# Weighing the pick on VectorE, with norms by token tile, bias rows on GpSimd and reordered levels, in a two-layer hybrid decoder

**Profile.** How to read it: one execution, slowest core, us unless ns; L and a number is a source line. 1 busy time by engine, 2 the same in 40 slices (tenths; PEclk the granted TensorE clock), 3 DMA queues, 4 the chain that set the end, 5 groups by cost and what they waited for, 6 DMA issues and landing times.

```text
span 1936.6 us, 24378 instructions
## 1 busy us (share of the span) xinstructions
PE 1797.0 (93%) x8818; PEld 1032.0 (53%) x8819; DVE 555.1 (29%) x1133; ACT 382.5 (20%) x695; POOL 56.0 (3%) x202
## 2 busy tenths in 40 slices
PE   2999997979999999999989999787999999999996
PEld 0667775444444444444457788444544444444443
DVE  0422167242211111111144115834221111111112
ACT  1013242011111111111121323401111111111111
POOL 0001000000110000000000000000011000000000
PEclk9999999889999999999989999897999999999998
DMA  9676731139999999999947543113899999999992
GB/s 360 199 279 244 254 109 44 65 115 361 409 408 410 408 394 389 389 391 392 365 138 259 198 152 131 44 44 114 308 407 409 409 409 398 388 391 390 393 390 79
DMA packets 185371, 553.52 MB, mean 286 GB/s; under 512 B 19920, under 2 KB 65976, under 8 KB 181200
## 3 DMA queue, kind: packets, MB, share of 16 engines
q1 hardware_dynamic: 170640, 506.64, 69.4%
q0 software_dynamic: 8064, 42.00, 5.5%
q10 hardware_dynamic: 6592, 3.86, 0.7%
HBM read 551.40 MB, written 1.05 MB: 285 GB/s over the span
## 4 chain that ended last, share of the span: by engine, by line
PE 84%; DVE 8%; issue 3%; ACT 2%; DMA 2%; ACTq 1%; DVEq 0%
PE pb L1465 25%; PE pb L1525 13%; PE pb L1426 9%; PE pb L1476 8%; PE pb L1536 7%; PE pb L1420 5%; PE pb L1684 3%; PE pb L1364 2%; PE pb L1442 1%; PE pb L1488 1%; DMA sel<-in_consts 1%; PE pb L1490 1%; PE pb L1498 1%; PE pb L1672 1%; DMA ada_w<-in_ada_w 1%
## 5 line engine op out<-in xcount | busy, mean ns | idle before, releaser
L1465 PE MATMUL pb<-ring,xe 128*64 128x512 f32 x1632 | 372.2, 598 | 0.0
L1525 PE MATMUL pb<-ring,hidT 128*64 128x512 f32 x1088 | 248.5, 597 | 7.0
L1426 PE MATMUL pb<-hT,ring 128*128 128x256 f32 x1024 | 228.9, 383 | 3.5 <-DVE pcol L947 3.5
L1426 PEld LDWEIGHTS pb<-hT,ring 128*128 128x128 f32 x1024 | 193.7, 191 | 43.6 <-issue 15.5
L1465 PEld LDWEIGHTS pb<-ring,xe 128*64 128x64 f32 x1632 | 108.2, 136 | 199.8 <-issue 199.3
L894 DVE SCALAR_TENSOR_TENSOR h<-sg,wslot,pb 128x256 f32<-128x256 f32 x68 | 32.7, 481 | 560.5 <-ACT sg L522 533.1
L1476 PE MATMUL pb<-pick,xthi 128*128 128x256 f32 x576 | 156.6, 305 | 1.7 <-issue 1.7
L522 ACT ACTIVATE sg<-pb 128x256 f32<-128x256 f32 x72 | 27.4, 384 | 655.7 <-PE pb L1465 632.0
L923 DVE TENSOR_TENSOR ylo<-pb,yhi 128x512 fp32r<-128x512 f32 x136 | 94.1, 692 | 204.2 <-ACT yhi L546 204.2
L1525 PEld LDWEIGHTS pb<-ring,hidT 128*64 128x64 f32 x1088 | 85.9, 136 | 123.6 <-issue 123.6
L1476 PE MATMUL pb<-pick,xtlo 128*128 128x256 f32 x576 | 142.7, 281 | 0.0
(11 more groups left out here) (312 smaller groups left out, 1520.7 us busy)
## 6 DMA issues: line engine op xcount, KB each, us to landing
ring<-in_exp_down SPq DMA_DIRECT2D x136, 1024.0 KB, 9.3
ring<-in_exp_gate SPq DMA_DIRECT2D x204, 512.0 KB, 7.4
ring<-in_exp_up SPq DMA_DIRECT2D x204, 512.0 KB, 9.1
ring<-in_w_in SPq DMA_DIRECT2D x44, 1024.0 KB, 6.1
ada_w<-in_ada_w POOLq DMA_DIRECT2D x40, 1024.0 KB, 7.4
ada_w<-in_exp_gate SPq DMA_DIRECT2D x68, 512.0 KB, 7.6
ada_w<-in_exp_up SPq DMA_DIRECT2D x68, 512.0 KB, 9.1
ring<-in_w_out SPq DMA_DIRECT2D x16, 1024.0 KB, 4.9
```

What stands on the lines that cost most here:

```text
L1426: ins = M(bank[:, T * c:T * c + T], w, hT[:, k, :], start=k == 0, stop=k == KD - 1)
L1465: ins = M(pb[4][rows, :], xe[:, q // 2, kk, cols], w[:, :, k, :], start=kk == 0, stop=kk == KD - 1)
L1525: ins = M(pb[6 + half][rows, :], hidT[:, 0, P * hc + ROOM * side:P * hc + ROOM * side + ROOM], pair_slot(which, 4 + side)[:, c:c + 512], s ...
```

**Old kernel.**

| | before |
|---|---|
| median of 3 runs | 1939.06 us (1933.61 to 1942.01) |
| profiled execution, its own time | 1938.49 us |
| span of the profile | 1936.6 us |
| mean granted TensorE clock | 0.97 of full speed |
| TensorE busy (matmul) | 1797.0 us, 93% |
| VectorE busy | 555.1 us, 29% |
| ScalarE busy | 382.5 us, 20% |
| GpSimd busy | 56.0 us, 3% |
| moved by DMA | 553.52 MB, 286 GB/s over the span |

**Task.**

```python
def reference(x, c, ...):                      # x (1, 256, 1024), c (1, 1024), all fp32
    for l in range(2):
        sh_m, sc_m, g_m, sh_f, sc_f, g_f = split(silu(c) @ ada_w[l] + ada_b[l], 6)
        h = rms_norm(x, norm_mix_w[l]) * (1 + sc_m) + sh_m
        mix = hybrid_mixer(h, ...)             # u = h @ w_in; three head groups; y @ w_out
        x = x + g_m * mix
        h = rms_norm(x, norm_ffn_w[l]) * (1 + sc_f) + sh_f
        x = x + g_f * moe_ffn(h, ...)
    return rms_norm(x, final_norm_w)

def hybrid_mixer(h, ...):                      # three groups read slices of u = h @ w_in
    # SSD: conv, silu, chunked scan, gated RMS norm; HGRN2: levels of decayed attention
    # RG-LRU:
    log_a = -8 * r * softplus(-lam)            # r, i: sigmoids of block-diagonal products
    a = exp(log_a)
    u = sqrt(-expm1(2 * log_a)) * (i * xb)
    h_lru = associative_scan(a, u)

def moe_ffn(h, ...):
    scores = sigmoid(tokens @ router_w)        # 64 experts, 8 chosen of each token
    w = scores[chosen] / sum(scores[chosen]) * 2.5
    routed = sum over chosen experts of w * ((silu(x @ wg[e]) * (x @ wu[e])) @ wd[e])
    return routed + shared expert
```

**Modification.**

- In the MoE loop, VectorE multiplies `pick` by the routing weights one pair ahead (`weigh_pick`). TensorE turns the weighed matrix, and its four small weight products per pair are gone. ScalarE copies the turned matrix and sums its rows in the same instruction, which gives the slot weights; VectorE makes `put` as "greater than zero" of the turned matrix.
- The norms are made by token tile: square, root, reciprocal and normed rows of tile 0 do not wait for tile 1. The last unit of the output projection goes token tile by token tile as well. The modulated copy is shared by VectorE and ScalarE.
- The constants come in one load in place of nine. The small parameters are loaded later and layer by layer. In the first layer TensorE turns the normed rows before the eight first `ada` units, and takes each pair of units as it lands.
- The bias rows of `ada` are added by GpSimd (the first one by VectorE), not by a product on TensorE.
- In the level loop of HGRN2, VectorE does `level_out(i)` ahead of `take(i - 1)`. The RG-LRU root uses 1 + a*a, with the square on ScalarE, in place of a sum and a reciprocal on VectorE.
- At the end of the first layer's MoE, `ada_cols` and the parameter transpose of the next layer stand before the last scatter.

```diff
-            cuts = [(ident, P), (tri, P), (neg, P), (ones, P), (lt8, 64), (iota, EXTRA), (spread, P), (sel4, 4), (sel2, 2)]
-            at = 0
-            for t, n in cuts:
-                act.dma_start(t[:, :], a["consts"][:, at:at + n]).then_inc(const_in, 16)
-                at += n
+            act.dma_start(consts[:, :], a["consts"]).then_inc(const_in, 16)
...
-            def rms(l, src, done):
-
-                for t in range(TT):
-                    act.wait_ge(x_done, 4 * l + 2 * t + 2)
-                    A(sqj[:, t, :], src[:, t, :], ACT.Square, accum_out=ss[:, t:t + 1]).then_inc(done, 1)
-                act.wait_ge(done, TT)
-                A(ss[:, 2:4], ss[:, 0:2], ACT.Sqrt, scale=1.0 / D, bias=eps[:, :]).then_inc(done, 1)
+            def rms(t, junk, done):
+
+                A(junk[:, t, :], x[:, t, :], ACT.Square, accum_out=ss[:, t:t + 1]).then_inc(done, 1)
+                act.wait_ge(done, 2 * t + 1)
+                A(ss[:, 2 + t:3 + t], ss[:, t:t + 1], ACT.Sqrt, scale=1.0 / D, bias=eps[:, :]).then_inc(done, 1)
+
+            def modulated(i, dst, banks, chunks, ready):
+
+                act.wait_ge(S["modc"], 2 * i + 2)
+                for b in (1, 3):
+                    act.wait_ge(chunks, b + 1)
+                    for kk in (2 * b, 2 * b + 1):
+                        A(dst[:, kk, :], banks[b][:, T * (kk % 2):T * (kk % 2) + T], ACT.Identity,
+                          scale=modc[:, i, 0, kk:kk + 1], bias=modc[:, i, 1, kk:kk + 1]).then_inc(ready, 1)
...
-            def put_copy(n):
+            def slot_weights(n):
+
                 act.wait_ge(S["pick_turned"], n + 1)
-                act.wait_ge(S["wslot"], 2 * n + 2)
-                if not isinstance(n, int) or n > 0:
-                    act.wait_ge(S["scattered"], n)
-                A(put[:, :], pb[5][:, 0:T], ACT.Copy).then_inc(S["put_ready"], 1)
+                act.wait_ge(S["h_ready"], TT + n)
+                A(slot_row[:, :], pb[5][:, 0:T], ACT.Copy, accum_out=wslot[:, :]).then_inc(S["wslot"], 1)
...
-                rms(l, x, S["ss_mix"])
+                for t in range(TT):
+                    act.wait_ge(x_done, 4 * l + 2 * t + 2)
+                    rms(t, sqj, S["ss_mix"])
                 if l == 0:
-                    ada_copy(ADA_START - 1)
+                    small_params(0)
+                modulated(0, hT, turn_banks, S["h_chunks"], S["hT_ready"])
+                if l == 0:
+                    act.wait_ge(params_in, 16 * 17)
+                    small_params(1)
+                    act.dma_start(masks[:, :, :], a["masks"].rearrange("p (l t) -> p l t", l=LEVELS)).then_inc(params_in, 16)
                 block_weights(l)
...
+                act.wait_ge(S["lru_tanh"], 2 * LRU_J)
+                A(lru_u, lru_a, ACT.Square).then_inc(S["lru_tanh"], 1)
                 decay(4)
+                decay(5)
                 act.wait_ge(S["lru_w"], 1)
                 A(lru_u, lru_u, ACT.Sqrt).then_inc(S["lru_sqrt"], 1)
-                decay(5)
+                decay(6)
                 act.wait_ge(S["lru_y"], 1)
                 A(lru_v, lru_r, ACT.Square).then_inc(S["lru_sq"], 1)
-                for i in range(6, LEVELS + 1):
+                for i in range(7, LEVELS + 1):
                     decay(i)
                 act.wait_ge(S["cross_done"], 1)
                 A(cross, pb[4][:, :], ACT.Copy).then_inc(S["cross_ready"], 1)
...
-                act.wait_ge(S["x_mid"], 4)
+                for t in range(TT):
+                    act.wait_ge(S["x_mid"], 2 * t + 2)
+                    rms(t, xn2, S["ss_ffn"])
                 act.dma_start(rw[:, :, :], a["router_w"][l].rearrange("(p k) e -> p k e", p=P)).then_inc(S["router_in"], 16)
-                rms2 = S["ss_ffn"]
-                for t in range(TT):
-                    A(xn2[:, t, :], x[:, t, :], ACT.Square, accum_out=ss[:, t:t + 1]).then_inc(rms2, 1)
-                act.wait_ge(rms2, TT)
-                A(ss[:, 2:4], ss[:, 0:2], ACT.Sqrt, scale=1.0 / D, bias=eps[:, :]).then_inc(rms2, 1)
+                act.wait_ge(ada_gate, 2 * l + 2)
+                for i in range(2):
+                    A(gates[:, 512 * i:512 * i + 512], pb[6 + i][:, :], ACT.Copy).then_inc(S["gates_f"], 1)
+                modulated(1, h2T, pb[0:4], S["h2_chunks"], S["h2_ready"])
                 act.wait_ge(S["logits"], 1)
                 A(sc[:, :, :], pb[7][:, 0:TT * E], ACT.Sigmoid).then_inc(S["scores"], 1)
...
+            def bias_add(n):
+
+                l, i, part = ADA_PASSES[n]
+                b = "AB".index(part)
+                rows = (ada_ffn if i else ada_mix)[:, b, :]
+                pool.wait_ge(bias_in[b], 16 * (n // 2 + 1))
+                pool.wait_ge(ada_rows, n + 1)
+                G.tensor_tensor(rows, rows, ada_bias[:, b, :], ALU.add).then_inc(ada_biased, 1)
...
-            def normed(src, dst, root, ready):
-                dve.wait_ge(root, TT + 1)
-                link(V.reciprocal(rstd[:, :], ss[:, 2:4]))
-                for t in range(TT):
-                    V.tensor_scalar(dst[:, t, :], src[:, t, :], rstd[:, t:t + 1], None, ALU.mult).then_inc(ready, 1)
+            def normed(t, dst, root, ready):
+                dve.wait_ge(root, 2 * t + 2)
+                link(V.reciprocal(rstd[:, t:t + 1], ss[:, 2 + t:3 + t]))
+                V.tensor_scalar(dst[:, t, :], x[:, t, :], rstd[:, t:t + 1], None, ALU.mult).then_inc(ready, 1)
+
+            def modulated(i, dst, banks, chunks, ready):
+                for b in (0, 2):
+                    dve.wait_ge(chunks, b + 1)
+                    for kk in (2 * b, 2 * b + 1):
+                        V.tensor_scalar(dst[:, kk, :], banks[b][:, T * (kk % 2):T * (kk % 2) + T],
+                                        modc[:, i, 0, kk:kk + 1], modc[:, i, 1, kk:kk + 1], ALU.mult,
+                                        ALU.add).then_inc(ready, 1)
...
+            def weigh_pick(n, q, quad):
+
+                if not isinstance(n, int) or n > 0:
+                    dve.wait_ge(S["pick_turned"], n)
+                dve.wait_ge(S["pick"], quad + 1)
+                cols = wts[:, :, 2 * n:2 * n + 2] if isinstance(n, int) else wts[:, :, bass.ds(2 * n, 2)]
+                of_pair = slice(SLOTS * (q % 2), SLOTS * (q % 2) + SLOTS)
+                two = lambda ap: ap.rearrange("p t (s c) -> p t s c", s=2)
+                V.tensor_tensor(two(weighed[:, :, :]), two(pick[:, q // 2, :, of_pair].bitcast(fp32)), bcast(cols, 3, ROOM),
+                                ALU.mult).then_inc(S["weighed"], 1)
+
+            def put_pick(n):
                 dve.wait_ge(S["pick_turned"], n + 1)
-                dve.wait_ge(S["h_ready"], TT + n)
-                for side in range(2):
-                    rows = slice(ROOM * side, ROOM * side + ROOM)
-                    V.tensor_copy(wslot[rows, :], pb[5][rows, T + side:T + side + 1]).then_inc(S["wslot"], 1)
+                if not isinstance(n, int) or n > 0:
+                    dve.wait_ge(S["scattered"], n)
+                V.tensor_scalar(put[:, :], pb[5][:, 0:T], 0.0, None, ALU.is_gt).then_inc(S["put_ready"], 1)
...
-            dve.wait_ge(const_in, 16 * 9)
-            V.tensor_copy(identr[:, :], ident[:, :]).then_inc(parts_made, 1)
-            V.tensor_copy(negr[:, :], neg[:, :]).then_inc(parts_made, 1)
-            dve.wait_ge(params_in, 16 * 17 * L)
             for l in range(L):
                 order[0], stage[0] = 0, "mix_order"
                 dve.wait_ge(mix_clear, l + 1)
-                V.memset(bd[:, :, :, :], 0.0).then_inc(S["prow_ready"], 1)
-                V.tensor_copy(prow_now[0:R_END, :],
-                              prow[0:R_END, bass.ds(l, 1), :].rearrange("r l p -> r (l p)")).then_inc(S["prow_ready"], 1)
-                own(V.tensor_copy(pnow[:, :], pall[:, bass.ds(l, 1), :].rearrange("p l c -> p (l c)")), S["pnow"], 1)
-                modulation(0, pb[4])
-                normed(x, xn, S["ss_mix"], S["xn_ready"])
-                for kk in range(KD):
-                    dve.wait_ge(S["h_chunks"], kk // 2 + 1)
-                    V.tensor_scalar(hT[:, kk, :], pb[kk // 2][:, T * (kk % 2):T * (kk % 2) + T],
-                                    modc[:, 0, 0, kk:kk + 1], modc[:, 0, 1, kk:kk + 1], ALU.mult,
-                                    ALU.add).then_inc(S["hT_ready"], 1)
+                if l == 0:
+                    for t in range(TT):
+                        normed(t, xn, S["ss_mix"], S["xn_ready"])
+                    params_now(0)
+                    dve.wait_ge(bias_in[0], 16)
+                    dve.wait_ge(ada_used, ADA_START)
+                    V.tensor_tensor(ada_mix[:, 0, :], pb[2][:, :], ada_bias[:, 0, :], ALU.add).then_inc(ada_rows, 1)
+                    modulation(0, pb[4])
+                else:
+                    modulation(0, pb[4])
+                    for t in range(TT):
+                        normed(t, xn, S["ss_mix"], S["xn_ready"])
```

(166 more changed lines are left out.)

104 lines of the change are left out of this document (57 added, 47 removed).

**After the run.** Change in run time: -3.6%.

The changed kernel takes 1867.49 us (median; 1865.21 to 1868.75). The kernel before, timed beside it, takes 1937.87 us. The ratio is 0.9636 with a 95% interval of 0.9612 to 0.9659, so about 70 us went. The profiled span fell from 1936.6 to 1863.3 us, by 73.3 us: the profiled execution of the changed kernel, at 1865.21 us, was the fastest of its four.

What follows compares the result with a forecast made beforehand. TensorE was taken to set the MoE loop's pace, above the DMA bound. Gains of 23 + 11 + 14 + 14 + 5 = 67 us, less 3 for new waits, took 1939 to 1875 us, range 1856 to 1899.

Steps and rivals of the forecast that it cites:

- the start: Start of layer 0: one constants load, with turns and ada products done as data land, brings the projections about 11 us earlier.
- the mixer: HGRN2 and RG-LRU part: reciprocal off the chain and takes overlapped, partly offset by ScalarE's square and TensorE's projections; 14 us.
- the loops: MoE loops of both layers: 0.34 us of weight products leaves each of 68 pairs, 23 us in all.
- the change of layer: Start of layer 1: the same work by token tile as after the output projection gains 3 us.
- the chain from the output projection to the router product: Serial stretch after the output projection: token-tile work and a halved 3.72 us copy save about 7 us a layer, 14 in all.
- The bound of the loads: MoE loop: 6.29 MB of weights at 409 GB/s needs 15.4 us a pair, below the predicted 15.73 us.
- The reciprocal: RG-LRU root in the mixer: VectorE's 6.57 us reciprocal leaves the chain, within the 7 us a layer forecast there.
- the order: HGRN2 level loop in the mixer: the new level order overlaps some takes; no size of its own given.
- Norms by token tile: After the output projection: the serial chain, done by token tile, loses about 7 us a layer, 14 in all.
- the 3 us set aside for new waits: Whole kernel: some 3 us subtracted from the summed gain of 67 us for waits the change might add.
- Bias rows: ada bias products taken off TensorE: a gain of 2 us.

**Why the prediction was right, and where its steps were wrong.**

The forecast was 1875 us in a range of 1856 to 1899; measured are 1867.49 us (ratio 0.9636). The sum came out near, in part by luck: the start, the mixer and the loops gained 5.1, 7.6 and 1.8 us more than their terms, while the change of layer fell 5.4 us and the chain from the output projection to the router product 1.9 us short. Several terms did not stand for what they were said to stand for.

**Main cause.** Two pieces bring 46 of the 73 us by which the span fell. In the MoE loops TensorE sets the pace, and four small products per pair left it: 12.5 and 12.4 us in the two layers. In the mixer, VectorE now makes the operands of the next HGRN2 level before it takes the results of the last one: 10.5 and 11.0 us. With the weight products alone put back, the changed kernel took 1892.68 us (ratio 0.9757), 23 us more; with the former order of levels alone (and the RG-LRU pieces in their former places) it took 1885.98 us (0.9717), 16 us more; with VectorE's reciprocal alone put back it took 1871.29 us (0.9644), no more than noise. The start brought another 16.1 us.

**The MoE loop: right.** The forecast took 0.34 us of the chain, times 68 pairs, for 23 us; the loops gained 24.8 us, and the products put back cost 23 us. (Before the change many pairs took 16.12 to 16.20 us and not 16.07, and with the products back they do again; no run parts why.) The bound of the loads, 6.29 MB at 409 GB/s or 15.4 us, was rightly seen to lie below: the pair went from 16.07 to 15.72 us. The slices now show 402 to 410 GB/s over nearly the whole loop. By this sum, an estimate, the next 0.3 us taken from TensorE in a pair is about the last that can count; no run tried that. VectorE's work in the loop rose from 106.5 to 124.3 us a layer and cost nothing that the pair shows, since VectorE idles for 7.8 us of each pair ahead of one instruction alone.

**The reciprocal: wrong, in the step that took it off the chain as a gain.** The forecast gave 14 us for both layers to the reciprocal of 6.57 us and, in a by-clause, to the order. Measured are 21.6 us, and most of them belong to the order: 16 us came back with the former order alone, and none that can be told from noise with the reciprocal alone. The four combinations of the stretch in layers 0 and 1, each from one trace, show it:

| | former order | changed order |
|---|---|---|
| with sum and reciprocal | 94.5, 95.8 us (kernel before) | 83.4, 83.4 us |
| without them | 94.1, 92.5 us | 84.0, 84.8 us (changed kernel; 83.3 to 83.4 us in four runs that changed something elsewhere) |

With the changed order the reciprocal runs while TensorE does output products and has its operands; with the former order, the kernel without it is 0.5 and 3.3 us shorter here, and the waits between the two engines stay. The chain of waits had named the reciprocal truly. But behind it stood a ring: TensorE's level product waited for VectorE's operands, VectorE made them only after taking the level before, and that level stood in TensorE's queue behind an output product of 7 us. With the former order put back alone, VectorE idled for 5.62 us at one such product and TensorE then for 2.59 us. The step that failed is that the reciprocal's 6.57 us would leave the time with the instruction. The Trainium skill, "PSUM — Partial Sum Buffer", section "Engine vs sequencer instructions", says that ScalarE, VectorE and GpSimd take their queues strictly in order and that TensorE's matmuls start and complete in program order; the trace with the former order agrees, as the level's 1.95 us start only when the 7.62 us product ahead of it is through.

**The start: right in kind, too small.** 11 us were forecast and 16.1 came. The forecast saw that TensorE waits for the constants until 34.7 us. With the constants in eight loads and all else at the start as changed, they landed at 28.8 us and the first projection came at 46.3 us, 7.1 us later than with one load. So 7.1 us are the single load, and the other 9.0 have the earlier landing even of many loads in them, and the turns and `ada` products put in another order; these two were not parted. What ends last at the start is now the late small parameters: the last of them is issued at 24.06 us and takes 8.13 us. The Trainium skill, "DMA: Bandwidth & Descriptors", section "Rules for kernel authors", advises to coalesce many small transfers into one large one. The runs agree: the median landing was 26.0 us after issue for the nine loads of the kernel before, 21.8 us for the eight, and 15.3 us for the one.

**Norms by token tile: the term near in size, by other parts than the forecast's and in part by luck.** The forecast gave 14 us to the serial chain from the output projection to the router product. From the HGRN2 copies into `yT` to the first pair, 12.1 us were gained in both layers together. Of these, the chain that the forecast meant, from the residual sum over the norm to the modulated copy, gives only 3.1 and 3.3 us, not 7 each. The step that failed is that this chain could shrink by 7 us with its end unchanged: behind it stood the load of the router's weights, issued only after the roots, and TensorE now waits for it (8.43 us on the chain, 4.9 us of idle time). With the load issued earlier alone, this stretch took 9.1 us and not 12.6 and 12.4, which is 6.6 us a layer less than before the change and near the forecast's 7, and the kernel took 1861.39 us (ratio 0.9579). So the 3 us set aside for new waits were too few: this one alone costs about 3.4 us a layer in the traces. Behind the router product the granted clock is lower: in layer 0 it is 0.83 up to the first pair against 0.91 before, the router product takes 7.09 us and not 5.73, and the shared expert's down product 8.80 and not 7.11, which gives 3.0 us back there and 1.0 in layer 1. The wait is not the cause of that: with the load issued earlier the way from the router product to the first pair took 39.0 and 40.9 us, against 41.0 and 39.0 with the wait and 38.0 before. What lowers the clock there stays open. The output products gave 6.3 and 3.5 us, which were not forecast. About 1.9 us a layer are the gate products, now in a gap (with them alone put back, this stretch took 23.3 us, and 21.4 us in nine of twelve cases with them early). Another 3.4 and 1.6 us come with a clock that was higher in the changed kernel's trace than in those nine cases, so they are luck and no gain of the change; without them the whole term would be about 7 us and not 12.1.

**The change of layer: wrong.** 3 us were forecast as a gain, and 2.4 us were lost. The step that failed is that only the norms by tile would count there. The column products and the parameter transpose ahead of the last scatter hold it up, and the residual sum behind it starts 11.3 us after the last down product begins, and not 6.3. The chain of waits there, before and then after the change:

```profile
985.59 3.67 PE pb L1525 x16
...
991.89 1.29 DVE gated L1323 x2
```

```profile
937.56 3.65 PE pb L1580 x16
...
948.86 1.29 DVE gated L1379 x2
```

In the scatter a product then took 0.63 us and not 0.39. With the two pieces put back behind the scatter, the way from the down product to the next projection took 18.8 us and not 23.5. They were moved into a place that looked free; the evacuation there takes only 1.4 us. The norms by tile do gain 2.6 us there, but the pieces ahead of the scatter eat them up.

**Bias rows: not shown.** 2 us were forecast; the projections, in which these products stood, gained 2.6 us in layer 0 and lost 1.6 us in layer 1. No run puts the bias products back alone. In layer 1 the first 128 projection products took 29.55 us and not 27.86, at a lower granted clock (0.94 against 1.00), which alone is more than the loss.

**What to carry to other kernels.**

A long instruction on the chain of waits is worth its length only if nothing else stands behind it. Where two engines hand work to and fro, look first at which handover waits behind a long piece of the partner's queue, and put "make the next operands" ahead of "take the last results". When a chain is shortened, look at the loads issued inside it: a load that ended just in time becomes the next wait, and asking for it earlier took another 11 us off here. In a loop paced by one engine, work taken off that engine came back in full here (24.8 us gained for 23 us of products), with the bound of the loads still 0.3 us a pair away; work out that bound first.

**What the runs showed of the hardware.**

The granted TensorE clock after one and the same short idle time is not the same from run to run. With 2.13 us of idle time ahead, the output product behind it took 7.13 us in layer 0 of the changed kernel and 8.83 us in layer 0 of five others; the whole stretch from the HGRN2 copies to the residual sum took 18.1 us in two cases, 19.8 in one and 21.4 in the other nine. The windows table gives a granted clock of 1.00 for it in layer 0 of the changed kernel and of 0.91 in layer 1.

The windows of the 4 us right behind that idle time show it in layer 0, with the clock at 1.00 in the stretches ahead of it in both traces: first the changed kernel, then the run with the reciprocal put back.

```profile
339.00:343.00 4.00, 3.98 (x10) 1.82 (x11) 0.00 (x0) 0.00 (x0) 0.00 (x0) 1.00 0.15 62
```

```profile
341.00:345.00 4.00, 4.00 (x6) 1.72 (x7) 0.00 (x0) 0.00 (x0) 0.00 (x0) 0.63 0.16 66
```

Nor did a shorter idle time bring the higher clock. Before the change TensorE idled for 10.77 us ahead of the transposes of the normed rows and for 1.6 us ahead of the router product, which took 5.73 and 5.82 us. In the changed kernel with the router's load issued earlier, it idled for 4.1 us at the first place and for 1.7 and 1.4 us at the second, and the router product took 7.06 us in both layers.

At the change of layer TensorE paused for 2.07 us inside one group of 32 products that has no wait in it:

```profile
942.10 1.12 PE L1424 MATMUL pb<-consts,ada_mix 128*64 128x2 f32 x14 [0.88 <-issue]
945.28 1.36 PE L1424 MATMUL pb<-consts,ada_mix 128*64 128x2 f32 x18 [2.07 <-issue]
```

With the group behind the scatter, the pause was 0.71 us. The view of the DMA queues shows five packets on queues of kind "instruction" between 936 and 962 us; no run tests whether they have to do with the pause.
